# Splitting the merge stage's w_up during the prompt's attention units, in memory shared by address

## The chip, the cores and the metric

The kernel runs on one core of one Trainium2 chip. The metric is the device time of one execution in microseconds (us); the median of several runs is compared. A core has five engines that run their own instruction streams and wait for each other by semaphores: PE (TensorE, matmuls), ACT (ScalarE), DVE (VectorE), POOL (GpSimd) and SP (SyncE, which here only issues DMAs). On each engine instructions run strictly in the order in which they were written.

## The reference

One layer of a bidirectional encoder over two requests, a sample of 1024 tokens and a prompt of 256 (1280 together), model width 1024:

```
h = rms_norm(x, g_mix);  proj = h @ w_in
o_attn = gqa_attention(aq, ak, av, ...) @ w_attn_up          # 8 heads of 64, 2 key heads, softmax
o_gla  = gla_branch(lq, lk, lv, lr, ...) @ w_gla_up          # gated linear attention, chunks of 64
merged = sigmoid(gate_a) * o_attn + sigmoid(gate_l) * o_gla
x = x + merged @ w_out
x = x + expert_choice_ffn(rms_norm(x, g_moe), ...)           # router, top-k, 16 experts
x = x + sigmoid(rms_norm(x, g_ple) @ w_ple_gate) * (p @ w_ple_proj);  y = rms_norm(x, g_final)
```

The change is about `w_attn_up` and `w_gla_up`, which the kernel stacks to one matrix `w_up` of 1024x1024, and about the moment at which it is brought into the form that the matmuls use.

## The kernel before

Matmuls with weights are made of three products, since each float is split into a high part (a copy rounded to the fp32r type, on ACT) and a low part (the rest, a subtraction on DVE). A `HeldWeights` has both halves of a 1024x1024 matrix in memory (`hi` and `lo`, 32 KB per partition each). A `Splitter` fills them in four pieces of 256 columns: `load` (L186) issues the DMA of a raw piece, 1 MB, from SP; `high` (L194) is the ACT copy, which waits for the load; `low` (L199) is the DVE subtraction, which waits for the copy; `wait_piece(eng, n)` waits until piece n is done, which also says that its raw buffer is free.

The stages run one after the other, with a barrier of all engines between them: norm and token-major projections, rope and feature-major projections, the **joint stage** (`stage_attention_beside_gla`), the **merge stage** (`stage_merge`), the experts, and the last stage.

**The joint stage** runs softmax attention in 80 units (token tile t of 10, head h of 8; units 0 to 63 are the sample's, 64 to 79 the prompt's, which see 256 keys only). Its loop is written out for each engine. In unit u PE transposes the probabilities (`turn`, L904), computes the scores of unit u+1 (`scores`, L895) and the product with v (`pv`, L914); ACT copies the transposed probabilities out (`evict`, L1034) and computes the exponentials of unit u+1 (`exp`, L1027); DVE takes the row maximum (L1189) and scales the result (L1194, L1197); every second unit a pair of heads is transposed (L921) and copied out (`evict_out`, L1042). Beside it GLA runs as a second program for each engine: each of its steps has a hook, a number of units, and `Beside.upto` writes it into the engine's stream when the attention loop has come to that unit, or that unit and a half. On ACT the hook of a whole unit u lies between `evict(u)` and `exp(u+1)`; on DVE the hook u + 0.5 lies after the scaling of unit u and before the row maximum of unit u+2. GLA's last steps lie in the prompt's units: squares (L1014), a square root (L1020), the normalisation of a pair of chunks (L1167), its transpose (`turn_final`, L877, before `pv` of its unit) and the final product (L1174) up to unit 75.

SP issues the loads of the stage, then piece 0 of w_up into the buffer `early`, then for each token tile the store of its attention output (`store_o`, L748); ahead of the last tile's store it issues twelve stores of GLA's output (`store_final`, L755), and after it eight more.

**The merge stage** goes over the tokens in five chunks of 256. It has w_up and w_out in memory. On SP it loads x (L1310), pieces 1 and 2 of w_up, then gates, piece 3, and the pieces of w_out, each as soon as a buffer (`places`) is free. ACT and DVE split x (L1468, L1527) and then `up` runs for eight feature tiles: 24 matmuls each (L159 to L161), the gate's sigmoid (L1460), products and sum on DVE (L1539, L1541), and its high (L1483) and low part (L1552). PE may be up to two feature tiles ahead of DVE. The rest of w_up and all of w_out are split in between, as `pieces_after` says: after feature tiles 1, 3, 5 and 7, the last two pieces of w_out after tile 7. `out` starts when w_out is whole.

## Time and profile before

| | us |
|---|---|
| median of 3 runs | 2541.5 (2539.59 to 2546.3) |
| the profiled execution | 2543.79 |
| span of its profile | 2542.0 |
| joint stage in it | about 650 to 1108 |
| first chunk of the merge stage up to `out` | 1108 to 1156 |

The span is the time from the first to the last instruction in the trace; 1.8 us lie around it. Times in the rows below are microseconds from the start of the span. In a row of the timeline stand start, duration, engine, line, operation, output<-inputs, the number of instructions merged into it, and in brackets how long the engine was idle before it and what ended that.

### The profile page before, as it was taken

To read this page: it belongs to the slowest core of one execution; us is meant where nothing else is said; L and a number is where in the kernel's file an instruction comes from. 1 tells how busy PE (TensorE), PEld (TensorE's weight loads), DVE (VectorE), ACT (ScalarE), POOL (GpSimd) and SP (SyncE) were. 2 spreads that over 40 slices of the span, in tenths; PEclk is the share of its full clock that TensorE was granted. 3 is DMA by queue.
4 is the path that set the end of the run, shared out by engine and by line. 5 is a ranking of instruction groups with operands and counts; after the bars stand their busy time and mean duration, and the time that the engine had idled before them with its cause. 6 is when DMAs were issued, how large, how long until landed. Compare 5 with 4: busy or idle time off the path is not lost. (4 is left out here: it accounts for less than half of the span.)

```text
span 2542.0 us, 36848 instructions
## 1 busy us (share of the span) xinstructions
PE 2261.0 (89%) x15323; PEld 2079.6 (82%) x15323; DVE 901.8 (35%) x1735; ACT 673.5 (26%) x1327; POOL 355.5 (14%) x278
## 2 busy tenths in 40 slices
PE   5997999997778888867998589999999999999698
PEld 5996888885566677757887489999999999999576
DVE  4205750002567754444357711121111111112354
ACT  4211221113544455543333101000111000112354
POOL 0111222112055521000000000000100100002100
PEclk9998999997888898869999689999999999999799
DMA  4213332213000020064321377777787776774321
GB/s 134 96 63 111 127 131 85 91 52 121 13 13 13 13 67 14 23 198 150 117 100 67 142 279 253 238 250 252 266 282 240 244 265 240 256 271 122 97 74 62
DMA packets 175422, 357.88 MB, mean 141 GB/s; under 512 B 9632, under 2 KB 51232, under 8 KB 172960
## 3 DMA queue, kind: packets, MB, share of 16 engines
q1 hardware_dynamic: 154928, 280.75, 31.5%
q0 software_dynamic: 20336, 74.85, 9.5%
q8 instruction: 120, 1.97, 0.3%
q14 instruction: 38, 0.31, 0.0%
HBM read 296.98 MB, written 58.59 MB: 140 GB/s over the span
## 5 line engine op out<-in xcount | busy, mean ns | idle before, releaser
L1882 PE MATMUL ps<-e_x,e_raw 128*128 128x160 f32 x4096 | 563.1, 300 | 1.0 <-DVE e_x L2014 1.0
L1882 PEld LDWEIGHTS ps<-e_x,e_raw 128*128 128x128 f32 x4096 | 559.1, 190 | 1.4 <-DVE e_x L2014 1.4
L1882 PE MATMUL ps<-e_h,e_raw 128*128 128x160 f32 x2048 | 292.7, 299 | 0.0
L1882 PEld LDWEIGHTS ps<-e_h,e_raw 128*128 128x128 f32 x2048 | 281.6, 190 | 0.0
L1189 DVE TENSOR_REDUCE a_stat<-ps 128x1 f32<-128x1024 f32 (+1 forms) x80 | 84.9, 1062 | 330.4 <-PE ps L895 330.4
L1969 ACT ACTIVATE aff_hidden<-ps 128x160 f32<-128x160 f32 x128 | 38.9, 304 | 522.5 <-PE ps L1882 522.5
L914 PEld LDWEIGHTS ps<-v_tok,a_ptr 128*128 128x128 f32 x1088 | 138.9, 205 | 24.8 <-ACT a_ptr L1034 13.8
L600 PE MATMUL ps<-act_hi,w_hi 128*128 128x512 f32 (+1 forms) x600 | 152.4, 362 | 7.5 <-PEq L255 7.5
L914 PE MATMUL ps<-v_tok,a_ptr 128*128 128x64 f32 x1088 | 146.7, 290 | 8.7 <-ACT a_at L1042 4.6
L600 PE MATMUL ps<-act_lo,w_hi 128*128 128x512 f32 (+1 forms) x600 | 150.2, 359 | 0.0
L2021 DVE TENSOR_TENSOR aff_hidden<-ps,aff_hidden 128x160 f32<-128x160 f32 x128 | 41.5, 324 | 305.9 <-ACT aff_hidden L1969 305.9
L600 PE MATMUL ps<-act_hi,w_lo 128*128 128x512 f32 (+1 forms) x600 | 150.0, 358 | 0.0
L904 PE MATMUL ps<-ident,a_p 128*128 128x128 f32 x544 | 94.8, 325 | 31.0 <-ACT a_p L1027 31.0
L600 PEld LDWEIGHTS ps<-act_hi,w_hi 128*128 128x128 f32 x600 | 100.3, 190 | 24.6 <-issue 7.7
L159 PE MATMUL ps<-w_hi,act_hi 128*128 128x256 f32 x400 | 115.2, 288 | 4.6 <-issue 4.6
L159 PE MATMUL ps<-m_xh,w_up_hi 128*128 128x256 f32 x320 | 94.0, 294 | 28.4 <-DVE m_xl L1527 16.6
L600 PEld LDWEIGHTS ps<-act_lo,w_hi 128*128 128x128 f32 x600 | 100.1, 189 | 17.9
L600 PEld LDWEIGHTS ps<-act_hi,w_lo 128*128 128x128 f32 x600 | 100.0, 188 | 17.8
L160 PE MATMUL ps<-w_lo,act_hi 128*128 128x256 f32 x400 | 114.3, 286 | 0.0
L161 PE MATMUL ps<-w_hi,act_lo 128*128 128x256 f32 x400 | 114.3, 286 | 0.0
L1976 ACT ACTIVATE aff_hidden<-ps 128x128 f32<-128x128 f32 x128 | 35.5, 278 | 286.4 <-PE ps L1882 286.0
L2024 DVE TENSOR_TENSOR e_h<-ps,aff_hidden 128x160 f32<-128x160 f32 x128 | 41.5, 325 | 192.6 <-PE ps L1882 192.6
(302 smaller groups left out, 3802.8 us busy)
## 6 DMA issues: line engine op xcount, KB each, us to landing
e_raw<-in_w_gate_e SPq DMA_DIRECT2D x32, 2048.0 KB, 8.0
e_raw<-in_w_up_e SPq DMA_DIRECT2D x32, 2048.0 KB, 12.1
e_raw<-in_w_down_e SPq DMA_DIRECT2D x32, 2048.0 KB, 9.0
w_raw<-in_w_blk SPq DMA_DIRECT2D x18, 1024.0 KB, 5.0
fm_scratch<-fm_out POOLq DMA_DIRECT2D x25, 640.0 KB, 3.2
early<-fm_scratch SPq DMA_DIRECT2D x80, 128.0 KB, 3.6
tm_scratch<-tm_out POOLq DMA_DIRECT2D x50, 128.0 KB, 2.0
n_x<-in_x SPq DMA_DIRECT2D x10, 512.0 KB, 3.6
```

The costliest lines, as they stand in the source:

```text
L159: pe.matmul(out, lh, rh, start=start, stop=False)
L160: pe.matmul(out, lh, rl, start=False, stop=False)
L161: return pe.matmul(out, ll, rh, start=False, stop=stop)
L600: last = pe.matmul(fm_bank[n % 2][:, c, 0:width], w, a[:, k, at:at + width], start=(k == 0 and w is wh and a is ah), stop=(k == KT - 1 and ...
L904: last = pe.transpose(ps_t[:, n * P:(n + 1) * P], p[:, n * P:(n + 1) * P], core.ident[:, :])
L914: last = pe.matmul(ps_o[u % 2], ptr[:, n, :], v_tok[:, a + n, h // G * HD:(h // G + 1) * HD], start=(n == 0), stop=(n == e - a - 1))
L1189: dve.tensor_reduce(s[:, 0:1], ps_s[:, 0:(e - a) * P], AX.X, ALU.max, negate=True).then_inc(A["max_done"], 1)
L1882: last = pe.matmul(ps[:, bank, 0:CAP], raw[slot][:, k, part * P:(part + 1) * P], src[:, k, :], start=(k == 0), stop=(k == KT - 1))
L1969: act.activation(sig[:, half, :], ps[:, half, 0:CAP], ACT.Sigmoid).then_inc(S["sig"], 1)
L1976: act.activation(yt_s[:, half, :], ps[:, 4 + half, 0:CAP_S], ACT.Copy).then_inc(S["yt_read"], 1)
L2021: dve.tensor_tensor(sig[:, half, :], ps[:, half, 0:CAP], sig[:, half, :], ALU.mult).then_inc(S["silu"], 1)
L2024: dve.tensor_tensor(h[:, ft, :], ps[:, 2 + half, 0:CAP], sig[:, half, :], ALU.mult).then_inc(S["hid"], 1)
```

## The change

Three things change together.

- `Region` is one block of 80 KB per partition, `shared`. The activations of the first two stages (`act_hi`, `act_lo`) fill it. In the joint stage GLA's `g_turn1`, `g_qk`, `g_att` and `g_b` lie in it, at 0, 20, 40 and 60 KB. `w_up_hi` and `w_up_lo` take its first 64 KB, and the merge stage's two raw places the last 16 KB. So w_up may be written once GLA has no more use for these tiles: `high` of piece 0 waits for the last output product (`out_mm`), `low` for the last squares (`sq_done`).
- All four pieces of w_up are split inside the joint stage: `high` at the hooks of units 69, 71, 73 and 75, `low` half a unit later. All use the one raw buffer `early`. SP issues the load of piece 1 ahead of the store of tile 8, when piece 0 is done; those of pieces 2 and 3 behind the twelve GLA stores, when pieces 1 and 2 are done.
- The merge stage has w_up whole when it starts. Its two raw places take pieces 0 and 1 of w_out at once, and w_out is split after feature tiles 0, 2, 4 and 6 of the first chunk.

GLA's ACT steps from the squares on are written as a sorted list of hooks instead of a loop, in the same order as before.

```diff
-        qk = sb("g_qk", [P, 2, HP, T])
+        planes = lambda name, n: shared.place(name, n * 2 * FLAT, [P, 2, HP, T])
+        qk = planes("g_qk", 1)
-        bcum = sb("g_b", [P, 2, HP, T])
-        att = sb("g_att", [P, PAIRS, GLA_H, P])
-        turns = [sb(f"g_turn{b}", [P, 2, HP, T]) for b in range(2)]
+        bcum = planes("g_b", 3)
+        att = shared.place("g_att", 2 * 2 * FLAT, [P, PAIRS, GLA_H, P])
+        turns = [sb("g_turn0", [P, 2, HP, T]), planes("g_turn1", 0)]
...
+        split_at = lambda n: out_at(TWOS - 1, 3) + 2 + 2 * n
...
             for t in range(NT):
+                if t == NT - 2:
+                    split_up.wait_piece(sp, 0)
+                    split_up.load(sp, 1)
                 if t == NT - 1:
                     for n in range(BATCH):
                         store_final(n)
+                    for n in (1, 2):
+                        split_up.wait_piece(sp, n)
+                        split_up.load(sp, n + 1)
                 store_o(t)
...
+                def split(n):
+                    if n == 0:
+                        act.wait_ge(S["out_mm"], TWOS)
+                    split_up.high(act, n)
...
+                items += [(split_at(n), split, (n,)) for n in range(KT // 2)]
...
+                def split(n):
+                    if n == 0:
+                        dve.wait_ge(S["sq_done"], TWOS)
+                    split_up.low(dve, n)
...
+                items += [(split_at(n) + 0.5, split, n) for n in range(KT // 2)]
...
-def stage_merge(core, top, w_up, split_up, early):
+def stage_merge(core, top, w_up, shared, early):
...
-        pieces_after = lambda c, ft: {1: [(split_up, 3)], 3: [(split_out, 0)], 5: [(split_out, 1)],
-                                      7: [(split_out, 2), (split_out, 3)]}.get(ft, []) if first_pass(c) else []
+        pieces_after = lambda c, ft: {0: [(split_out, 0)], 2: [(split_out, 1)], 4: [(split_out, 2)], 6: [(split_out, 3)]}.get(ft, []) if first_pass(c) else []
...
-            for n in (1, 2):
-                split_up.load(sp, n)
+            for n in (0, 1):
+                split_out.load(sp, n)
...
-            split_up.wait_piece(sp, 0)
             load_gates(0, range(0, 4))
-            split_up.wait_piece(sp, 1)
-            split_up.load(sp, 3)
...
-            split_up.wait_piece(sp, 2)
-            split_out.load(sp, 0)
-            load_gates(0, range(4, 6))
-            split_up.wait_piece(sp, 3)
-            split_out.load(sp, 1)
-            load_gates(0, range(6, 7))
             split_out.wait_piece(sp, 0)
             split_out.load(sp, 2)
-            load_gates(0, range(7, 8))
+            load_gates(0, range(4, 6))
             split_out.wait_piece(sp, 1)
             split_out.load(sp, 3)
+            load_gates(0, range(6, 8))
...
-                if isinstance(c, int) and c == 0:
-                    split_up.high(act, 0)
...
-                if first_pass(c):
-                    split_up.high(act, 1)
-                    split_up.high(act, 2)
...
-                if c == 0:
-                    split_up.low(dve, 0)
...
-                if first_pass(c):
-                    split_up.low(dve, 1)
-                    split_up.low(dve, 2)
```

ACT in the joint stage, from `evict(71)` to `exp(74)`, before (`a_ptr` is the evicted tile, `a_p` the exponentials, `a_at` the copied pair of heads):

```order
L1034 ACTIVATE a_ptr<-ps 128x256 [waits a_pv_done,a_t_done]
L1027 ACTIVATE a_p,a_total<-ps,a_stat 128x256 [waits a_t_done,a_o_done,a_max_done]
L1034 ACTIVATE a_ptr<-ps 128x256 [waits a_pv_done,a_t_done]
L1042 ACTIVATE a_at<-ps 128x128 [waits a_ot_done]
L1027 ACTIVATE a_p,a_total<-ps,a_stat 128x256 [waits a_t_done,a_o_done,a_max_done]
```

The same place of ACT now:

```order
L1067 ACTIVATE a_ptr<-ps 128x256 [waits a_pv_done,a_t_done]
L210 ACTIVATE w_up_hi<-early 128x8x256 [waits m_up_loaded1]
L1060 ACTIVATE a_p,a_total<-ps,a_stat 128x256 [waits a_t_done,a_o_done,a_max_done]
L1067 ACTIVATE a_ptr<-ps 128x256 [waits a_pv_done,a_t_done]
L1075 ACTIVATE a_at<-ps 128x128 [waits a_ot_done]
L1060 ACTIVATE a_p,a_total<-ps,a_stat 128x256 [waits a_t_done,a_o_done,a_max_done]
L1067 ACTIVATE a_ptr<-ps 128x256 [waits a_pv_done,a_t_done]
L210 ACTIVATE w_up_hi<-early 128x8x256 [waits m_up_loaded2]
```

The copy of a piece, with its wait for the piece's load, has come between an eviction and the next unit's exponentials, in every second unit.

SP's queue at the end of the joint stage, from the store of tile 8 on, before:

```order
L748 DMA up_in_scratch<-a_at 128x4x128 [waits a_ot_read] x9
L755 DMA up_in_scratch<-g_turn 128x2x128 [waits g_s_final]
L755 DMA up_in_scratch<-g_turn 128x2x128 x3
L755 DMA up_in_scratch<-g_turn 128x2x128 [waits g_s_final]
L755 DMA up_in_scratch<-g_turn 128x2x128 x3
L755 DMA up_in_scratch<-g_turn 128x2x128 [waits g_s_final]
L755 DMA up_in_scratch<-g_turn 128x2x128 x3
L748 DMA up_in_scratch<-a_at 128x4x128 [waits a_ot_read]
```

And now:

```order
L765 DMA up_in_scratch<-a_at 128x4x128 [waits a_ot_read] x8
L202 DMA early<-in_w_up 128x8x256 [waits m_up_split1]
L765 DMA up_in_scratch<-a_at 128x4x128 [waits a_ot_read]
L772 DMA up_in_scratch<-g_turn 128x2x128 [waits g_s_final]
L772 DMA up_in_scratch<-g_turn 128x2x128 x3
L772 DMA up_in_scratch<-g_turn 128x2x128 [waits g_s_final]
L772 DMA up_in_scratch<-g_turn 128x2x128 x3
L772 DMA up_in_scratch<-g_turn 128x2x128 [waits g_s_final]
L772 DMA up_in_scratch<-g_turn 128x2x128 x3
L202 DMA early<-in_w_up 128x8x256 [waits m_up_split1] x2
L765 DMA up_in_scratch<-a_at 128x4x128 [waits a_ot_read]
```

One load has come ahead of the store of tile 8 and two behind the twelve GLA stores, each of them waiting for `m_up_split1`, the count of finished pieces.

ACT in the first chunk of the merge stage, around the last feature tiles, before:

```order
L194 ACTIVATE w_out_hi<-m_place 128x8x256 [waits m_out_loaded1]
L1460 ACTIVATE early<-early 128x512 [waits r_rt_done0]
L1483 ACTIVATE m_mh<-early 128x256 [waits m_s_sum0]
L1483 ACTIVATE m_mh<-early 128x256 [waits m_s_sum1]
L194 ACTIVATE w_out_hi<-m_place 128x8x256 [waits m_out_loaded2]
L194 ACTIVATE w_out_hi<-m_place 128x8x256 [waits m_out_loaded3]
```

And now:

```order
L210 ACTIVATE w_out_hi<-m_place_9677 128x8x256 [waits m_out_loaded2]
L1487 ACTIVATE early<-early 128x512 [waits r_ms_done1]
L1505 ACTIVATE m_mh<-early 128x256 [waits m_s_sum1]
L1487 ACTIVATE early<-early 128x512 [waits r_rt_done0]
L1505 ACTIVATE m_mh<-early 128x256 [waits m_s_sum0]
L210 ACTIVATE w_out_hi<-m_place_9676 128x8x256 [waits m_out_loaded3]
L1505 ACTIVATE m_mh<-early 128x256 [waits m_s_sum1]
```

The last piece of w_out is now copied ahead of the last feature tile's high part, and only one instead of two pieces lies at the end.

## Rows read from the trace of the kernel before

**Rows 1.** Windows: engines' busy us (instructions), then PE's clock, DMA share, GB/s.

```profile
1065.00:1100.00 35.00, 26.61 (x117) 23.18 (x115) 18.76 (x52) 14.42 (x43) 0.00 (x0) 0.52 0.19 53
...
1146.00:1156.00 10.00, 0.05 (x1) 0.09 (x1) 7.71 (x10) 4.81 (x5) 0.00 (x0) 0.63 0.30 105
```

**Rows 2.** Timeline of ACT, units 69 to 72 of the joint stage.

```profile
1067.14 0.21 ACT L1020 ACTIVATE g_stat<-g_stat 128x16 f32<-128x16 f32 x1
...
1068.66 0.47 ACT L1027 ACTIVATE a_p<-ps,a_stat 128x256 f32<-128x256 f32 x1
...
1072.67 0.38 ACT L1034 ACTIVATE a_ptr<-ps 128x256 f32<-128x256 f32 x1 [1.22 <-PE ps L904]
1074.36 0.47 ACT L1027 ACTIVATE a_p<-ps,a_stat 128x256 f32<-128x256 f32 x1 [1.30 <-DVE a_stat L1189]
1074.73 0.19 ACT L1027 ACTIVATION_READ_ACCUMULATOR a_p<-ps,a_stat 128x1 f32 x1
...
1077.01 0.28 ACT L1042 ACTIVATE a_at<-ps 128x128 f32<-128x128 f32 x1 [0.26 <-PE ps L921]
```

**Rows 3.** Line L199 in the merge stage: duration of `low` (ns min/median/max).

```profile
L199 DVE TENSOR_TENSOR w_up_lo<-m_place,w_up_hi x3: 2292/2293/2293, 1118.4 to 1129.5; 128x2048 fp32r<-128x2048 f32 x3
```

**Rows 4.** Line L194 in the merge stage: duration of `high` (ns min/median/max).

```profile
L194 ACT ACTIVATE w_up_hi<-m_place x3: 1900/1911/1913, 1116.5 to 1127.5; 128x2048 fp32r<-128x2048 f32 x3
```

**Rows 5.** Timeline of DVE, around the hooks 69.5 and 71.5.

```profile
1069.57 0.68 DVE L1167 TENSOR_TENSOR g_diff<-g_diff,g_stat 128x512 f32<-128x512 f32 x1
...
1077.60 0.42 DVE L1189 TENSOR_REDUCE a_stat<-ps 128x1 f32<-128x256 f32 x1
```

**Rows 6.** Timeline of PE: `turn` of units 72, 74 and 76.

```profile
1075.69 0.64 PE L904 MATMUL ps<-ident,a_p 128*128 128x128 f32 x2
...
1083.09 0.63 PE L904 MATMUL ps<-ident,a_p 128*128 128x128 f32 x2
...
1090.47 0.64 PE L904 MATMUL ps<-ident,a_p 128*128 128x128 f32 x2
```

**Rows 7.** DMA issues: KB each, median us to landing; the stretch 1145 to 1148.

```profile
m_place<-in_w_out SPq DMA_DIRECT2D x1, 1024.0 KB, 5.2
```

**Rows 8.** DMA issues of the whole span.

```profile
m_place<-in_w_out SPq DMA_DIRECT2D x4, 1024.0 KB, 6.2
...
m_place<-in_w_up SPq DMA_DIRECT2D x3, 1024.0 KB, 7.9
```

**Rows 9.** Timeline of SP: the store of tile 8 and the twelve GLA stores.

```profile
1077.31 0.36 SPq L748 DMA_DIRECT2D up_in_scratch<-a_at  x1
1077.71 6.41 SPq L755 DMA_DIRECT2D up_in_scratch<-g_turn  x12
```

**Rows 10.** Timeline of ACT: exponentials of units 74 and 76, eviction of unit 75.

```profile
1081.75 0.47 ACT L1027 ACTIVATE a_p<-ps,a_stat 128x256 f32<-128x256 f32 x1 [1.30 <-DVE a_stat L1189]
...
1087.45 0.38 ACT L1034 ACTIVATE a_ptr<-ps 128x256 f32<-128x256 f32 x1 [1.45 <-PE ps L904]
...
1089.13 0.47 ACT L1027 ACTIVATE a_p<-ps,a_stat 128x256 f32<-128x256 f32 x1 [1.30 <-DVE a_stat L1189]
```

**Rows 11.** Timeline of ACT: the high part of x in the merge stage.

```profile
1113.48 1.91 ACT L1468 ACTIVATE m_xh<-m_x 128x2048 fp32r<-128x2048 f32 x1 [3.42 <-DMA m_x<-up_in_scratch]
```

**Rows 12.** Timeline of PE: first matmul of `up`, of feature tile 7, of `out`.

```profile
1117.77 0.58 PE L159 MATMUL ps<-m_xh,w_up_hi 128*128 128x256 f32 x1 [16.56 <-DVE m_xl L1527]
...
1139.53 0.35 PE L159 MATMUL ps<-m_xh,w_up_hi 128*128 128x256 f32 x1 [1.05 <-DVE early L1539]
...
1155.95 0.77 PE L159 MATMUL ps<-w_out_hi,m_mh 128*128 128x512 f32 x1 [10.43 <-DVE w_out_lo L199]
```

**Rows 13.** Timeline of DVE: last feature tile's steps and the last two pieces.

```profile
1147.38 0.68 DVE L1539 TENSOR_TENSOR early<-ps,early 128x512 f32<-128x512 f32 x1
...
1150.80 4.71 DVE L199 TENSOR_TENSOR w_out_lo<-m_place,w_out_hi 128x2048 fp32r<-128x2048 f32 x2 [1.95 <-ACT w_out_hi L194]
1155.42 0.42 DVE L1552 TENSOR_TENSOR m_ml<-early,m_mh 128x256 fp32r<-128x256 f32 x1
```

More of the change, by code:

```diff
@@ L137, in release_old, with __init__, place @@
         self.old = []
+class Region:
+    def __init__(self, nc, mem, name, words):
+        self.nc, self.words = nc, words
+        self.offset = nc.sbuf_base
+        mem.enter_context(nc.sbuf_tensor(name, [P, words], F32))
+    def place(self, name, at, shape, dt=F32):
+        words = 1
+        for n in shape[1:]:
+            words *= n
+        assert at + words <= self.words
+        return self.nc.alloc_sbuf_tensor_at(name, shape, dt, offset=self.offset + 4 * at)
 def hold(pool):
@@ L633, in upto, with stage_attention_beside_gla @@
             self.next = next(self.program, self.END)
-def stage_attention_beside_gla(core, kh, kl, v_tok, q2, split_up, spare):
+def stage_attention_beside_gla(core, kh, kl, v_tok, q2, shared, split_up, spare):
     nc, io = core.nc, core.io
@@ L1006, in gla, with square, root @@
                     yield ST_AT + 1 + 3 * (h + 1)
-                for n in range(TWOS):
-                    yield two_out(n) + 1
-                    act.wait_ge(S["out_read"], 2 * n + 2)
-                    for i, (a, h) in enumerate(TWO):
-                        if i == 4:
-                            yield two_out(n) + 1.5
+                def square(n, i):
+                    if i == 0:
+                        act.wait_ge(S["out_read"], 2 * n + 2)
+                    for a, h in TWO[4 * i:4 * i + 4]:
                         col = (2 * n + a) * GLA_H + h
                         last = act.activation(squares[:, 2 * n + a, h, :], out[:, 2 * n + a, h, :], ACT.Square, accum_out=stat[:, 0, col:col + 1])
-                    last.then_inc(S["sq_done"], 1)
-                    if n + 1 in (BATCH, TWOS):
-                        b = (BATCH, TWOS).index(n + 1)
-                        yield rt_at(b)
-                        act.wait_ge(S["ms_done"], b + 1)
-                        act.activation(stat[:, 2, batch[b]], stat[:, 1, batch[b]], ACT.Sqrt).then_inc(S["rt_done"], 1)
+                    if i == 1:
+                        last.then_inc(S["sq_done"], 1)
+                def root(b):
+                    act.wait_ge(S["ms_done"], b + 1)
+                    act.activation(stat[:, 2, batch[b]], stat[:, 1, batch[b]], ACT.Sqrt).then_inc(S["rt_done"], 1)
+                def split(n):
+                    if n == 0:
+                        act.wait_ge(S["out_mm"], TWOS)
+                    split_up.high(act, n)
+                items = [(two_out(n) + 1 + i / 2, square, (n, i)) for n in range(TWOS) for i in range(2)]
+                items += [(rt_at(b), root, (b,)) for b in range(2)]
+                items += [(split_at(n), split, (n,)) for n in range(KT // 2)]
+                for hook, emit, args in sorted(items, key=lambda item: item[0]):
+                    yield hook
+                    emit(*args)
             def exp(u):
@@ L1268, in stage_merge @@
         aff = top.aff
-        places = [early[:, :, :]] + [sb(f"m_place{n}", [P, KT, WB])[:, :, :] for n in (1, 2)]
-        split_up.pieces = [piece[:3] + (places[(0, 1, 2, 1)[n]],) for n, piece in enumerate(split_up.pieces)]
-        w_up.place(core, mem, "w_up")
+        places = [early[:, :, :]] + [shared.place(f"m_place{n}", (2 * D + (n - 1) * WB) * KT, [P, KT, WB])[:, :, :] for n in (1, 2)]
         w_out = HeldWeights(io["w_out"])
@@ L2255, in program @@
                 early = early_mem.enter_context(nc.sbuf_tensor("early", [P, KT, WB], F32))
+                shared = Region(nc, early_mem, "shared", 2 * KT * T)
                 w_up = HeldWeights(io["w_up"])
+                w_up.hi, w_up.lo = (shared.place(f"w_up_{half}", n * KT * D, [P, KT, D], F32R) for n, half in enumerate(("hi", "lo")))
                 split_up = Splitter(core, "m_up", [(w_up, slice(0, KT), slice(c * WB, (c + 1) * WB), early[:, :, :])
@@ L2263, in program @@
                     with ExitStack() as act_mem:
-                        ah = act_mem.enter_context(nc.sbuf_tensor("act_hi", [P, KT, T], F32R))
-                        al = act_mem.enter_context(nc.sbuf_tensor("act_lo", [P, KT, T], F32R))
+                        ah, al = (shared.place(f"act_{half}", n * KT * T, [P, KT, T], F32R) for n, half in enumerate(("hi", "lo")))
                         ring = WeightRing(core, act_mem)
```

6 lines of the change are left out of this document (2 added, 4 removed).

## The prediction

> **What bounds the kernel now.** I read the windows first [rows 1]. From 1065 to 1100, the prompt's units, no engine is full: DVE is busy 18.76 of 35 us, ACT 14.42, and PE's 26.61 are at a granted clock of 0.52, the lower of its two levels (1.2 GHz). Such a stretch is set by a chain of waits from engine to engine, not by an engine's work. From 1146 to 1156, at the end of the merge stage's first chunk, PE does nothing and DVE is busy 7.71 of 10 us. So the change takes work from a place where some of it is waited for, and puts it where the engines have idle time, but idle time inside a chain.
>
> The timelines then show the places. In the prompt's units ACT's exponentials wait for DVE's row maximum (1.30 us idle ahead of unit 72's) and its evictions for PE [rows 2]. In the merge stage PE's first matmul at 1117.77 waits for the low part of x, and that chain begins with x's transfer: ACT idles 3.42 us for it although piece 0 has been copied before [rows 11, 12]. So w_up does not hold the start of `up`; x does. What w_up costs is further on: it keeps the raw buffers, ACT and DVE, so that two pieces of w_out are left for the end of the chunk, and `out` starts 10.43 us after the last matmul of `up` [rows 12, 13].
>
> **The joint stage: what four splits cost there.** A copy takes 1.91 us on ACT [rows 4], a subtraction 2.29 us on DVE [rows 3]. ACT's copy stands between `evict(u)` and `exp(u+1)`, and PE's next transpose needs that exp. If a piece's load has not landed, ACT waits with everything behind it, exp first. And the loads can't be early: there is one raw buffer, and the next load goes out only when the piece before it is through DVE. I follow the shift of PE's `turn` against before, piece by piece.
>
> Piece 0 (hook 69) was loaded long ago. ACT there runs without idle time from the square root at 1067.14 through the table load to the exp at 1068.66 [rows 2], so the copy goes straight on the path: shift 1.9 us. DVE's part ends next. It can start when the normalisation of its unit is done, at 1070.2 [rows 5], and ends at 1072.5 (from here on I leave the thousand out: 72.5).
>
> Piece 1 (hook 71): SP issues its load at about 72.5. How long does it take? The nearest row is a 1 MB load of w_out with no other traffic, 5.2 us [rows 7]; the median of the four such loads is 6.2, that of three of w_up, which share the queues, 7.9 [rows 8]. Nothing else moves here, so 5.2: it lands at 77.7. ACT was there after `evict(71)`, at 1072.67 + 0.38 [rows 2] + 1.9, that is 74.95, and idles 2.75 us. Copy to 79.6, exp(72) at 79.65 instead of 74.36, later by 5.3. In the old trace the exp ended at 74.93 with its accumulator read and `turn(72)` began at 75.69 [rows 6], so 0.75 us is slack: shift 4.55. The subtraction ends at 81.95 and the row maximum behind it starts 4.4 later than its 77.60 [rows 5], which is inside that shift.
>
> Piece 2 (hook 73): its load stands behind the store of tile 8 and twelve GLA stores. These start after the pair of heads is copied out (77.01) and SP needs from 77.31 to 84.12 for them [rows 2, 9]. All this moves by 4.55, so the load is issued at 88.7. It queues behind the last stores' data, so I take 6.2: landing at 94.9. Copy to 96.8, exp(74) at 96.85 instead of 81.75 [rows 10], later by 15.1; less the slack, `turn(74)` (83.09 before [rows 6]) is later by 14.35. This piece alone adds 9.8 us, because of the 6.8 us that SP issues ahead of its load.
>
> Piece 3 (hook 75): its load goes out when piece 2's subtraction is done, at 99.2, and lands at 104.4. ACT was there after `evict(75)`, 87.45 + 0.38 + 14.35 = 102.2 [rows 10]. Copy to 106.3, exp(76) at 106.35 instead of 89.13, later by 17.2, `turn(76)` (90.47 before) by 16.5.
>
> Behind that nothing is new, the last subtraction hides up to 0.3 us as piece 1's did, and the stage ends **16.5 us later**. Of these some 6.5 are the work itself (1.9 for piece 0, about 1.5 for each other: 2.29 on DVE ahead of the row maximum less 0.75 of slack), 10 are ACT waiting for loads.
>
> The Trainium skill, "DMA: Bandwidth & Descriptors", section "Anatomy of one DMA", fits a transfer (issued from GpSimd) by 2.0 us plus bytes over 436 GB/s; that is 4.4 us for 1 MB, below this trace's shortest, 5.2. By its figure each of three landings would be 0.8 us (piece 2's 1.8) sooner and the total 3.4 us lower; I keep to the row.
>
> Lower end of this cost: loads in no time leave the 6.5 us of work. Higher end: each load takes 7.9 [rows 8], 2.7 + 1.7 + 2.7 = 7.1 more, 23.6 us.
>
> **The merge stage: what comes back.** The chain x load, xh, xl is as before, and w_out's two loads behind x take the place of w_up's two: first matmul at the same distance from the stage's start, no gain. In `up` PE had small waits for DVE, 1.05 us ahead of feature tile 7 [rows 12], since a subtraction of 2.29 us holds up a product. Now there is again one split for each two feature tiles, after 0, 2, 4 and 6, so `up` ends about where it ended; as they stand one tile earlier and there is one more ahead of tile 7, I allow 0.7 us for it. The loads of pieces 2 and 3 go out when 0 and 1 are done, about 7 us ahead of their copies, against 6.2: covered.
>
> The tail changes. Before, after the last product (1147.38) came two copies and two subtractions, 4.71 us for the latter, ending at 1155.5, and then the last low part [rows 13]. Now one piece is left there, and it stands ahead of the last product: PE ends `up`; the subtraction, started some 1.2 us later than PE's end, holds DVE for 2.3; then product 0.7, sum 0.4, high part 0.4 and two low parts 0.8: 5.3 us where 10.43 stood. Gain 5.1, less the 0.7: **4.4 us**. Lower end: the one subtraction that has left the tail, 2.3. Higher end: the whole gap but the chain product, sum, high and low part (about 2.3), 8.1.
>
> Where the activations and GLA's tiles lie in memory costs nothing: the instructions and their sizes are the same, and so are the stages before and after.
>
> **Sum.** +16.5 - 4.4 = +12.1 us. The profiled execution took 2543.8 and would take 2555.9; it lies 2.3 above the median of the runs shown, 2541.5, so the forecast for the median is **2553.6**. The least difference that a measurement of this kernel tells from none is 0.3%, 7.6 us.
>
> **Rivals.**
> - *The loads hide.* If the pieces land before ACT asks, only the 6.5 us of work is paid: net +2.1, 2543.6, within 0.3%. For it: ACT has 1.3 us idle in each unit. Against it: a unit pair is 7.4 us and must hold DVE's part, the issue, 5.2 us of transfer and the copy, 11 in all; and piece 2 has 6.8 us of stores ahead.
> - *It ends faster.* The splits vanish in the idle time and the merge stage gives more than its tail: with the work at 6.5 and the gain at its 8.1, 2539.9, still within 0.3%. To be faster by more, joint stage cost would have to be under 0.5 us even at the full gain; that needs ACT's order of instructions not to matter, and decides at the exp behind the copy: if that still starts within 0.75 us of before, this holds. The idle time is there, but the row maximum stands behind DVE's subtraction.
> - *The loads are slow.* 7.9 us each with the stores' traffic around: +23.6 - 4.4 = +19.2, 2560.7. For it: the longer landings of w_up in the merge stage; against it: those had up to two transfers ahead of them.
>
> **How the numbers follow.** Forecast (net +8 to +17): 0.67. Slow loads (above +17): 0.13. Loads mostly hidden (within 7.6 of nothing): 0.15. Faster by over 0.3%: 0.05. The range of 8 in 10 leaves out the worst of both sides: from 2545.5 (net +4, half of the waits gone) to 2561. Faster 0.05, same 0.16, slower 0.79.
>
> **What would show it.** Right: three idle times of ACT ahead of `w_up_hi`, ended by the DMA, of about 2.7, 9 and 2 us; the second load issued right behind twelve stores; the stage's barrier at about 1124.5 instead of 1108.1; in the merge stage a gap of 5 us ahead of `out` instead of 10.43. Wrong: copies that start with no idle time (the loads hid), a gap ahead of `out` that is as before (then a load of w_out or the gates came late), or a first matmul of `up` that lies nearer to the stage's start than before.

## The result and the profile after

The changed kernel takes **2560.7 us** (median of 7 runs, 2552.09 to 2569.33) where the kernel before takes 2542.5 (7 runs of the same chip, 2539.59 to 2546.3). The ratio is 1.0061, 95% interval 1.0045 to 1.0078, so it is slower by 15.5 us (11.4 to 19.8); the two medians by themselves lie 18.2 us apart. The forecast was 2553.6, with a range up to 2561.0: the median lies inside it by 0.3 us. The span of the profiled execution is 2558.9 us, 16.9 more than before.

ACT in the prompt's units of the kernel after, the four copies of w_up's pieces and the exponentials behind two of them (start, duration, engine, line, operation, output<-inputs, and in brackets the idle time ahead and what ended it):

```profile
1068.33 0.21 ACT L1041 ACTIVATE g_stat<-g_stat 128x16 f32<-128x16 f32 x1
1068.45 1.89 ACT L210 ACTIVATE w_up_hi<-early 128x2048 fp32r<-128x2048 f32 x1
1070.37 1.28 ACT L1060 ACT_TABLE_LOAD   x1
1071.66 0.47 ACT L1060 ACTIVATE a_p<-ps,a_stat 128x256 f32<-128x256 f32 x1
...
1078.81 1.91 ACT L210 ACTIVATE w_up_hi<-early 128x2048 fp32r<-128x2048 f32 x1 [2.76 <-DMA early<-in_w_up]
...
1095.26 1.91 ACT L210 ACTIVATE w_up_hi<-early 128x2048 fp32r<-128x2048 f32 x1 [10.12 <-DMA early<-in_w_up]
1097.07 0.46 ACT L1060 ACTIVATE a_p<-ps,a_stat 128x256 f32<-128x256 f32 x1
...
1104.95 1.91 ACT L210 ACTIVATE w_up_hi<-early 128x2048 fp32r<-128x2048 f32 x1 [3.37 <-DMA early<-in_w_up]
1106.77 0.46 ACT L1060 ACTIVATE a_p<-ps,a_stat 128x256 f32<-128x256 f32 x1
```

Three of the four copies find ACT waiting for the load, 2.76, 10.12 and 3.37 us; the first starts at once behind the square root, where before only a table load stood between square root and exp. SP's queue of the same kernel, to the start of the merge stage (issue time, then how long the issues took):

```profile
1073.67 0.37 SPq L202 DMA_DIRECT2D early<-in_w_up  x1
1082.90 0.36 SPq L765 DMA_DIRECT2D up_in_scratch<-a_at  x1
1083.30 6.38 SPq L772 DMA_DIRECT2D up_in_scratch<-g_turn  x12
1089.73 10.16 SPq L202 DMA_DIRECT2D early<-in_w_up  x2
...
1125.27 0.36 SPq L1346 DMA_DIRECT2D m_x<-up_in_scratch  x1
1125.68 2.35 SPq L202 DMA_DIRECT2D m_place<-in_w_out  x2
```

The load of piece 2 goes out at 1089.73, right behind the twelve stores [rows 9], and ACT's copy of it starts at 1095.26, 5.5 us later. The merge stage begins at 1125.27 (x's issue), where before it began at 1108.14; 1.2 us of this difference lie ahead of the change's first step.

In the merge stage, PE's first matmul of `up`, its waits in `up`, and the first matmul of `out`, of after:

```profile
1136.55 0.58 PE L175 MATMUL ps<-m_xh,w_up_hi 128*128 128x256 f32 x1 [18.20 <-DVE m_xl L1547]
...
1147.47 0.39 PE L175 MATMUL ps<-m_xh,w_up_hi 128*128 128x256 f32 x1 [0.67 <-DVE early L1556]
...
1154.50 0.39 PE L175 MATMUL ps<-m_xh,w_up_hi 128*128 128x256 f32 x1 [1.01 <-DVE early L1556]
...
1161.54 0.39 PE L175 MATMUL ps<-m_xh,w_up_hi 128*128 128x256 f32 x1 [1.01 <-DVE early L1556]
...
1169.97 0.77 PE L175 MATMUL ps<-w_out_hi,m_mh 128*128 128x512 f32 x1 [5.30 <-issue]
```

The waits inside `up` are about as before: 0.67, 1.01 and 1.01 us now, 0.46, 0.71 and 1.05 then, the last of them in [rows 12]. The gap ahead of `out` is 5.30 where it was 10.43. DVE and ACT of after show why: one subtraction of w_out is left there, ahead of the last product instead of behind it [rows 13].

```profile
1165.62 2.29 DVE L215 TENSOR_TENSOR w_out_lo<-m_place,w_out_hi 128x2048 fp32r<-128x2048 f32 x1 [1.95 <-ACT w_out_hi L210]
1167.83 0.68 DVE L1556 TENSOR_TENSOR early<-ps,early 128x512 f32<-128x512 f32 x1
1168.54 0.42 DVE L1558 TENSOR_TENSOR early<-early 128x256 f32<-128x256 f32 x1
1168.89 0.99 DVE L1569 TENSOR_TENSOR m_ml<-early,m_mh 128x256 fp32r<-128x256 f32 x2
```

```profile
1169.00 0.42 ACT L1505 ACTIVATE m_mh<-early 128x256 fp32r<-128x256 f32 x1 [3.42 <-DVE early L1558]
```

**A ruler inside the kernel.** Whole executions scatter by 10 to 19 us, also those of the kernel before (2531.73 to 2550.54 in 35 runs beside one of the experiments). So I compare a stretch that holds all that the change touches, from **A**, ACT's square root of 128x16 in unit 69, over **B**, SP's issue of x at the start of the merge stage, and **C**, the first matmul of `up`, to **D**, the first matmul of `out`. Before, the rows give A = 1067.14, B = 1108.14, C = 1117.77 and D = 1155.95 [rows 2, 11, 12]; x is the time from B to ACT's copy `m_xh`. All in us:

| kernel | A to B | x | B to C | B to D | A to D |
|---|---|---|---|---|---|
| before | 41.00 | 5.34 | 9.63 | 47.81 | 88.81 |
| before, second trace | 40.19 | 5.61 | 9.90 | 47.95 | 88.14 |
| after | 56.94 | 6.99 | 11.28 | 44.70 | 101.64 |
| after, second trace | 56.53 | 6.86 | 11.15 | 44.82 | 101.35 |
| load2_first | 50.92 | 6.99 | 11.28 | 45.71 | 96.63 |
| loads_early | 45.80 | 7.17 | 11.46 | 45.10 | 90.90 |
| work_only | 45.77 | 6.68 | 10.97 | 44.95 | 90.72 |
| out_splits_late | 56.41 | 6.91 | 11.19 | 47.54 | 103.95 |
| loads_after_x | 56.42 | 6.64 | 10.93 | 45.17 | 101.59 |
| at_the_seam | 41.05 | 6.66 | 10.95 | 45.38 | 86.43 |
| pad_act | 56.59 | 7.18 | 11.47 | 44.91 | 101.50 |
| pad_dve | 57.43 | 6.51 | 10.80 | 44.25 | 101.68 |
| pad_pe | 56.93 | 5.52 | 9.81 | 43.80 | 100.73 |
| seam_pad_pe | 40.25 | 5.49 | 9.78 | 43.60 | 83.85 |

Two traces of one kernel agree within 0.8 us here. The 0.8 us between the two of before lie ahead of the exp of unit 73, which starts 10.91 us behind A in the first and 10.11 us in the second; both values come back in other kernels (10.92 in at_the_seam, 10.10 in seam_pad_pe), so I give differences of A to B against both where it matters. The change costs 12.8 us (13.2 between the second traces): +15.9 before B, -3.1 behind it. The rest of the 16.9 us between the two profiled spans lies where the kernels do the same: 1.2 ahead of A, 2.9 behind D.

### The profile page after: what moved, and what is told of

Its sections match the earlier page's. It is cut to its first block and busy times, and to the rows that moved or that the text cites. A ratio compares the mean times of both kernels' runs of the same rounds, so it can differ in the third digit from the quotient of the medians.

```text
span 2558.9 us, 36816 instructions
## 1 busy us (share of the span) xinstructions
PE 2265.2 (89%) x15323; PEld 2081.7 (81%) x15323; DVE 902.1 (35%) x1735; ACT 673.2 (26%) x1327; POOL 355.2 (14%) x278
## 5 line engine op out<-in xcount | busy, mean ns | idle before, releaser
L927 PEld LDWEIGHTS ps<-ident,a_p 128*128 128x128 f32 x544 | 72.3, 165 | 60.1 <-ACT a_p L1060 52.4
L175 PE MATMUL ps<-m_xh,w_up_hi 128*128 128x256 f32 x320 | 94.2, 294 | 30.1 <-DVE m_xl L1547 18.2
```

Source lines behind the costliest of these rows:

```text
L175: pe.matmul(out, lh, rh, start=start, stop=False)
L927: last = pe.transpose(ps_t[:, n * P:(n + 1) * P], p[:, n * P:(n + 1) * P], core.ident[:, :])
```

## The experiments

The kernels are changes to the kernel after, unless said otherwise.

**The change once more, with more runs.** No edit.

> The changed kernel itself, run beside the others. Theory (ACT waits for the loads of pieces 1 to 3, one raw buffer, stores ahead of piece 2's load): joint stage 16 us longer than before, merge stage up to its first output product 3 us shorter, so 2553 to 2562, and in the profile the same three waits of ACT for the loads, 2.8, 10.1 and 3.4 us, each within 1 us. Rival (the loss is spread over the kernel or lies in the last stage, as the 2.7 us between the last experts and the end of the profiled run suggest): the three waits vary by several us and the last stage is again 2 to 3 us longer than before.

2556.8 us (12 runs, 2545.0 to 2561.87) against 2542.7 (35 runs), ratio 1.0051 (1.003 to 1.0073). ACT waits 2.76, 9.96 and 3.10 us. The 13 us of the stretch lie inside both intervals; the 18 us between the first medians did not need a cause of their own. Behind D this trace takes 1387.2 us, the two of before 1386.1 and 1386.5, so the 2.9 us that the first trace had lost there did not come again in full.

**Piece 2's load ahead of the twelve stores.**

```diff
                 if t == NT - 1:
+                    split_up.wait_piece(sp, 1)
+                    split_up.load(sp, 2)
                     for n in range(BATCH):
                         store_final(n)
-                    for n in (1, 2):
-                        split_up.wait_piece(sp, n)
-                        split_up.load(sp, n + 1)
+                    split_up.wait_piece(sp, 2)
+                    split_up.load(sp, 3)
```

> One move on SP: the load of piece 2 is issued ahead of the twelve GLA stores instead of behind them. Theory (SP's issue order is the largest single part): the 10.1 us wait of ACT ahead of piece 2's copy falls to about 3.5, since the load goes out 6.4 us earlier; the others stay; 6 to 7 us less than the changed kernel. Rival (the transfers are slow because they share the DMA engines with the stores): the load then shares them with the stores behind it, lands later than 5.4 us after issue, and less than 3 us are won.

2551.5 us (10 runs), ratio 1.0044 (1.0024 to 1.0064). ACT's three waits are 2.73, 4.54 and 2.93 us, and A to B is 50.92, 5.8 us less than the 56.7 of after's two traces. So 5.6 of the 10.1 us of the middle wait were made by the load's place in SP's queue; the rest is the load itself behind the one raw buffer. The wait didn't shrink by the whole 6.4 us of the stores, and the gain is just under the 6 to 7 us that I had expected: the load goes out 6.4 us earlier but takes longer, with the stores behind it. SP and ACT of load2_first:

```profile
1079.13 0.51 SPq L202 DMA_DIRECT2D early<-in_w_up  x1
1079.68 7.61 SPq L772 DMA_DIRECT2D up_in_scratch<-g_turn  x12
```

```profile
1085.51 1.91 ACT L210 ACTIVATE w_up_hi<-early 128x2048 fp32r<-128x2048 f32 x1 [4.54 <-DMA early<-in_w_up]
```

From issue to copy it is 6.4 us instead of 5.5, and the twelve stores take SP 7.61 us instead of 6.38.

**All loads early.** The last 16 KB of the region, which hold the merge stage's places later, become two more raw buffers; SP waits until GLA has done with them and issues the three loads ahead of tile 8's store, the third when piece 0 is done.

```diff
+        raws = [split_up.pieces[0][3]] + [shared.place(f"g_raw{n}", (2 * D + (n - 1) * WB) * KT, [P, KT, WB])[:, :, :] for n in (1, 2)]
+        split_up.pieces = [piece[:3] + (raws[(0, 1, 2, 0)[n]],) for n, piece in enumerate(split_up.pieces)]
...
                 if t == NT - 2:
-                    split_up.wait_piece(sp, 0)
+                    sp.wait_ge(S["out_mm"], TWOS)
+                    sp.wait_ge(S["sq_done"], TWOS)
                     split_up.load(sp, 1)
+                    split_up.load(sp, 2)
+                    split_up.wait_piece(sp, 0)
+                    split_up.load(sp, 3)
...
-                    for n in (1, 2):
-                        split_up.wait_piece(sp, n)
-                        split_up.load(sp, n + 1)
```

> Pieces 1 and 2 get raw buffers of their own in the last 16 KB of the shared region (free once GLA's last squares are done), and SP issues both loads ahead of the store of tile 8; piece 3's load follows when piece 0 is done. The places of the splits in the units stay. Theory: no wait for a load is left; what remains in the joint stage is the work, 1.9 us for piece 0 and some 1.5 for each other, 6.5 in all instead of 16; time 9 to 10 us below the changed kernel, 2 to 4 above before. Rival (the copies and subtractions in the units are free, as each engine has over 1 us idle in a unit, and only the waits cost): joint stage within 1.5 us of before, kernel 2 to 4 us faster than before.

2545.1 us (10 runs), ratio 1.0014 (0.9994 to 1.0033), not told from before. No copy waits for a load any more, and A to B is 45.80: 4.8 us above before (5.6 above its second trace), 10.9 below the mean of after's two. Splitting in the joint stage costs some 5 us by its work, and 11 us more by one raw buffer and the load's place in one queue.

**The work without the loads.** Pieces 1 to 3 are not loaded, their copies take what is in the buffer; three quarters of w_up are wrong.

```diff
-                if t == NT - 2:
-                    split_up.wait_piece(sp, 0)
-                    split_up.load(sp, 1)
...
-                    for n in (1, 2):
-                        split_up.wait_piece(sp, n)
-                        split_up.load(sp, n + 1)
...
-                    split_up.high(act, n)
+                    if n == 0:
+                        split_up.high(act, n)
+                    else:
+                        w, k_, c_, raw = split_up.pieces[n]
+                        act.activation(w.hi[:, k_, c_], raw, ACT.Copy).then_inc(split_up.high_done, 1)
```

> Pieces 1 to 3 of w_up are not loaded: their copies and subtractions take piece 0's raw data again, at their places in units 71, 73 and 75, so three loads are left out and w_up is wrong in 768 columns. Theory (the prediction's price for the bare work, 1.9 + 3 x 1.5 = 6.4 us in the joint stage): the stretch from the square root in unit 69 to the stage's end is 5 to 6.5 us longer than before's 41.0, as in the kernel with early loads (45.8). Rival (the loads' traffic in that kernel made part of its 4.8 us): this one is shorter than 45.8 by 1 us or more.

2548.8 us (8 runs) against 2544.8 (14), ratio 1.0012 (0.9989 to 1.0035). A to B is 45.77, the same as in loads_early within 0.03 us, and 4.8 us above before (5.6 above its second trace), where I had expected 5 to 6.5 and the prediction had 6.5. So in loads_early the transfers themselves were wholly hidden, and this difference is ACT's copies and DVE's subtractions. Counted from A, the exponentials that stand behind the copies start so late:

| exp of unit | before | work_only | after |
|---|---|---|---|
| 70 | 1.52 | 3.33 (+1.8) | 3.33 (+1.8) |
| 72 | 7.22 | 9.42 (+2.2) | 12.30 (+5.1) |
| 74 | 14.61 | 18.35 (+3.7) | 28.74 (+14.1) |
| 76 | 21.99 | 26.22 (+4.2) | 38.44 (+16.5) |

From row to row work_only falls back by a further 0.4, 1.5 and 0.5 us, and by 0.5 behind the last: 3.0 us for the three later pieces together, where I had 1.5 for each. (A row lies between a copy and the subtraction that belongs to it, so the steps can't be put down to single pieces.)

The table also shows what the waits cost. ACT's three waits of after add up to 16.25 us, but after lies only 11.2 us above work_only at B. The first cost its whole length (the exp of unit 72 is 2.9 us later than in work_only, the wait 2.76), the second 7.5 of 10.12 and the third 1.8 of 3.37; behind the third another 1.0 comes back. Part of the work's own cost is paid during a wait: the exps of units 73, 75 and 77 wait 2.97, 2.19 and 1.59 us for DVE in work_only, and 0.54 each in after.

**The splits of w_out back at feature tiles 3, 5 and 7.** Two of them stand at the end again, as before; SP's loads of the gates are reordered to allow it.

```diff
-        pieces_after = lambda c, ft: {0: [(split_out, 0)], 2: [(split_out, 1)], 4: [(split_out, 2)], 6: [(split_out, 3)]}.get(ft, []) if first_pass(c) else []
+        pieces_after = lambda c, ft: {3: [(split_out, 0)], 5: [(split_out, 1)], 7: [(split_out, 2), (split_out, 3)]}.get(ft, []) if first_pass(c) else []
```

> The changed kernel with w_out's pieces split after feature tiles 3, 5, 7 and 7 as before, and the gates' loads in an order that allows it. Theory (what the merge stage wins comes from the one split that has left its tail): the gap ahead of the first output product goes from 5.3 back to about 10.4 us, the stage up to there takes 4 to 5 us more than the changed kernel's 44.7, that is about 49, even above before's 47.8 because x is later. Rival (the gain comes from w_up's splits being gone from the start of the stage): 46 or less.

2555.1 us (5 runs), ratio 1.0054 (1.0026 to 1.0082). B to D is 47.54, 2.8 us more than after. PE's waits of this kernel behind its first matmul:

```profile
1155.67 0.39 PE L175 MATMUL ps<-m_xh,w_up_hi 128*128 128x256 f32 x1 [0.67 <-DVE early L1556]
1172.19 0.77 PE L175 MATMUL ps<-w_out_hi,m_mh 128*128 128x512 f32 x1 [10.51 <-DVE w_out_lo L215]
```

The gap ahead of `out` is back at 10.51 us. I had expected B to D at about 49 if this gap were all, and 46 or less if the gain came from w_up's splits being gone from the start of the stage; 47.54 lies between, and both have a part. From C to D it is 38.18 us before, 36.35 here and 33.42 in after. With the gap as before, 1.8 us are won: w_up's splits are gone from `up`, whose waits are only 0.67 us in all here, 2.22 before. The other 2.9 us are the earlier splits of w_out: 5.2 us less gap, paid for in part by 2.0 us more of waits inside `up` (2.69 in after).

**w_out's loads behind x.** In all traces with the shared region x had come 6.6 to 7.2 us after its issue, where I had counted on the 5.34 of before. The nearest suspect were the loads and gates that SP issues right behind it.

```diff
+            sp.wait_ge(S["first_x_in"], 16)
             for n in (0, 1):
                 split_out.load(sp, n)
```

> The changed kernel with the first two loads of w_out (and with them the gates) issued only when the first x has landed. Theory (x is late because it shares the DMA engines with what is issued right behind it): x is in ACT's hands 5.3 us or less after its issue instead of 7.0. Rival (x is late for another reason, its place in memory or the time of its own source rows): it stays at 6.5 or more. Either way the gates then come later: the first feature tile's product may wait for them by some us.

2558.9 us (4 runs), ratio 1.0068 (1.0042 to 1.0094). x still takes 6.64 us, with nothing behind it. **This theory fell.** But the trace, now without other traffic, shows what x's transfer looks like. DMA of loads_after_x, 8 us from 1124.2 on (x's issue is at 1124.25), in 40 slices of 0.2 us (busy tenths of the 16 DMA engines, GB/s):

```profile
DMA  0000078989699999999999621000000000000019
GB/s 0 0 0 0 0 82 102 179 159 154 174 287 348 384 364 435 353 364 364 374 358 364 220 77 41 20 26 26 26 20 26 0 0 0 0 0 0 0 36 169
...
q1 hardware_dynamic: 1080, 1.09, 47.7%
q8 instruction: 1, 0.02, 0.8%
```

Most of x has come after 4.5 us; then 1.6 us follow in which the rate falls to 20 to 26 GB/s, about what one DMA engine of 16 moves of the 350 to 380. I read it so that x is there but for one DMA engine's part; the trace doesn't name a packet's engine. And one packet of another queue lies in this stretch, `q8 instruction`.

**Where the packet comes from.** I looked for that packet around B in every trace. In after (window 1127.9 to 1129.4) and in before (1116.3 to 1117.8) it reads (packets, MB, share of 16 engines' time):

```profile
q8 instruction: 1, 0.02, 4.2%
```

```profile
q8 instruction: 1, 0.02, 4.8%
```

4.2% of 16 times 1.5 us is 1.0 us on one DMA engine. In the traces of the kernels with the shared region that had run by then it lies 2.4 to 3.0 us after x's issue; in the two of before 8.3 and 8.5 us after it, when x is there. The theory: it is the fetch of one engine's next instructions, and the change, which moves instructions between stages, has moved it onto x. Three kernels add instructions without use at the start of the joint stage, one engine each:

```diff
+            for i in range(24):
+                act.activation(pad[:, i:i + 1], core.ident[:, i:i + 1], ACT.Copy)
             exp(0)
```

```diff
+            for i in range(24):
+                dve.memset(pad[:, i:i + 1], 0.0)
             row_max(0)
```

```diff
+            for i in range(12):
+                pe.transpose(ps_ot, core.ident[:, :], core.ident[:, :])
             scores(0)
```

> Adds 24 copies of one column each to ACT's instructions at the start of the joint stage, into an unused tile; nothing else. Open question: x of the merge stage lands 6.6 to 7.2 us after its issue in all eight traces of kernels with the shared region, and 5.3 and 5.6 us in the two of the kernel before. The traces show one packet of the instruction queue (0.02 MB, some 1 us on one DMA engine) 2.4 to 3 us after the issue of x in the former, and 8.4 us after it in the latter. Theory (the packet is the fetch of one engine's next instructions, it falls on x's transfer because the change has moved instructions, and it holds up the part of x that shares its DMA engine): if it is ACT's, 24 instructions more shift it some 15 to 25 us earlier, no packet lies in x's transfer, and x is copied 5.3 to 5.6 us after its issue. Rival (another engine's fetch, or x is late for another reason): packet at 2.5 to 3 us and x at 6.6 to 7.0 us as before.

> The same with 24 memsets of one column on DVE instead of ACT's copies. Theory for DVE: the packet of the instruction queue moves some 10 to 20 us earlier and x is copied 5.3 to 5.6 us after its issue. Rival: packet at 2.5 to 3 us, x at 6.6 to 7.0 us.

> The same with 12 transposes of the identity (24 instructions of PE with the weight loads) ahead of the first scores. Theory for PE: the packet of the instruction queue moves some 5 to 10 us earlier and x is copied 5.3 to 5.6 us after its issue. Rival: packet at 2.5 to 3 us, x at 6.6 to 7.0 us. If neither of the three moves it, the fetch is SP's or POOL's.

| kernel | packet against x's issue | x |
|---|---|---|
| after | +3.0 | 6.99 |
| pad_act | +3.2 | 7.18 |
| pad_dve | +1.2 | 6.51 |
| pad_pe | -8.5 | 5.52 |
| before | +8.5 | 5.34 |

(One run each: 2558.4, 2551.1 and 2546.1 us; single whole times tell nothing here.) ACT's leave it where it was and DVE's move it by 2 us instead of 10 to 20; only PE's move it out of x's way, by 11.5 us where I had 5 to 10, and with it x's delay goes: 5.52 us, as before. DMA of pad_pe, window 1104 to 1106, where the packet now lies alone (one slice is 0.05 us):

```profile
DMA  0000000000000009000000000000000000000000
GB/s 0 0 0 0 0 0 0 0 0 0 0 0 0 0 0 328 0 0 0 0 0 0 0 0 0 0 0 0 0 0 0 0 0 0 0 0 0 0 0 0
```

So x's delay goes with the place of this packet, and PE's instructions move it; that it is PE's instruction fetch is what fits. Why the change itself moved it from 8.5 us behind x's issue to 3.0 I can't say. What the packet shows, 1.0 us on one DMA engine, is less than the 1.5 us by which x is late; the rest I can't tell from the trace. Of the delay 0.9 us arrive at D (B to D 44.70 and 43.80).

**A version that leaves the units alone.** Pieces 0 and 1, loaded early as in loads_early, are split behind the last unit; piece 2 at the start of the merge stage while x comes; piece 3 behind `m_xl`. w_out's splits stay at 0, 2, 4 and 6.

```diff
-                items += [(split_at(n), split, (n,)) for n in range(KT // 2)]
+                items += [(ANY, split, (n,)) for n in range(2)]
...
-            for n in (0, 1):
-                split_out.load(sp, n)
+            split_up.load(sp, 3)
+            split_up.wait_piece(sp, 2)
+            split_out.load(sp, 0)
...
+                if first_pass(c):
+                    split_up.high(act, 2)
```

> The region and the early loads are kept, no split stands in a unit: pieces 0 and 1 are split behind the last unit of the joint stage, while its last stores drain (6.6 us in which ACT and DVE were idle before), piece 2 at the start of the merge stage while x is on its way, piece 3 behind the low part of x while PE does its first feature tile. w_out's splits stay after feature tiles 0, 2, 4 and 6. Theory (costs come from the place in the chain, not from the work): joint stage within 1 us of before, merge stage up to its first output product 3 to 4 us shorter, kernel 2538 to 2541 where before gives 2542.5. Rival: the extra load in the merge stage's start makes x or the gates later by as much as is won, within 1 us of before.

2538.6 us (12 runs), ratio 0.9989 (0.9967 to 1.001): not told from before by its time. In the stretch it is 1.7 to 2.4 us shorter than before's two traces. A to B is 41.05, and 41.00 in the trace of before whose exp of unit 73 comes at the same distance from A, so the two splits behind the last unit cost nothing there. B to D is 2.4 to 2.6 us shorter, less than the 3 to 4 that I had expected; x is late here too, 6.66 us. ACT of at_the_seam:

```profile
1097.49 1.90 ACT L210 ACTIVATE w_up_hi<-early 128x2048 fp32r<-128x2048 f32 x1
1099.29 1.90 ACT L210 ACTIVATE w_up_hi<-g_raw 128x2048 fp32r<-128x2048 f32 x1
1104.29 1.91 ACT L210 ACTIVATE w_up_hi<-g_raw 128x2048 fp32r<-128x2048 f32 x1 [3.09 <-PEq L665]
1110.93 1.91 ACT L1500 ACTIVATE m_xh<-m_x 128x2048 fp32r<-128x2048 f32 x1 [4.73 <-DMA m_x<-up_in_scratch]
```

The copies of pieces 0 and 1 run while SP still issues the last stores, the third while x comes: three places where ACT had waited anyway.

**Both together**: at_the_seam with pad_pe's transposes.

> at_the_seam with the 12 transposes of pad_pe ahead of the first scores, to see whether what the two runs gave adds up. In pad_pe the packet of the instruction queue had left x's transfer (9 us ahead of x's issue instead of 3 us behind it), x was copied 5.52 us after its issue instead of 7.0, and the first product with w_out came 0.9 us sooner. Theory: packet ahead of x here too, x at 5.5 instead of 6.66, and from the last square root to the first product with w_out 85.3 us (at_the_seam 86.43, before 88.81 and 88.14), 3 us less than before; the 12 transposes themselves cost about 3 us at the start of the joint stage if nothing hides them, so the whole time is within 0.2% of before (2 us above to 4 below). Rival (x is late in this order for the load of piece 2 behind it): x at 6.7 and 86.4 us.

The packet lies 8.5 us ahead of x's issue again, x is 5.49 us and A to D 83.85, 4.3 to 5.0 us less than before. I had expected 85.3 and 3 us; some 0.8 of what is more lies ahead of unit 73, as in the second trace of before. The whole time is 2542.8 (12 runs) against 2541.8 (17), ratio 1.0003 (0.9983 to 1.0023). The stretch gives rather more than expected and the whole shows none of it: a gain of 0.2%, less what the transposes cost ahead of A, is inside what these runs can tell. No version beats the kernel before by a time that could be measured.

## Why the prediction was right, and where it was off

The direction and the mechanism held, and so did the range, the last with luck: the first median is 2560.7, 0.3 us inside its end, while the second set of runs gives 2556.8. Step by step, by its own terms:

- **Piece 0: 1.9 us.** Measured 1.81 (exp of unit 70). Right.
- **Piece 1: ACT idle 2.75, shift of the exp 5.3.** Measured 2.76 and 5.1. The landing of 5.2 us [rows 7] was the right row: from SP's issue to ACT's copy it was 5.1 us. (It was not the shortest of that trace, as the prediction says: its page has 18 loads of 1 MB of `w_raw` at a median of 5.0.)
- **Piece 2: idle about 9, exp 15.1 later, load behind twelve stores.** 10.12 and 14.1. The order was right, and load2_first shows it by removing it. The transfer was a little shorter than my 6.2 (5.5), though the stores' data stood ahead of it; so here too rows 7 was nearer than the median in rows 8.
- **Piece 3: idle 2, exp 17.2 later.** 3.37 and 16.5. ACT was there 33.3 us behind A instead of 35.1, since the work had cost less, and waited the longer for a load that landed within 0.7 us of where I had it.
- **The joint stage, +16.5.** Measured +15.9. The sum hit, its two parts less so: I took **6.5 us of work and 10 of waiting**, and the runs show **4.8 and 11** (5.6 and 11 against the second trace of before). That the errors cancel isn't all chance: where ACT stands waiting for a load, less work only makes the wait longer. The work term was mis-sized: "about 1.5 for each other" piece should have been about 1. I charged DVE's 2.29 us in full against the row maximum, less 0.75 of slack. In work_only the exp of the odd unit behind a subtraction does come 4 us late (unit 73: 14.92 us from A, 10.91 before), but the units behind it make up a part.
- **The merge stage, -4.4.** Measured -3.1. The gap ahead of `out` came out at 5.30 us where 5.3 was forecast, but that is luck: the prediction's own terms (1.2, 2.3, 0.7, 0.4, 0.4 and 0.8) add up to 5.8. In the trace the subtraction starts 0.95 us behind PE's end, not 1.2, and the last high part (ACT at 1169.00) runs beside a low part on DVE and adds next to nothing. `up` itself became 0.4 us longer, where I had allowed 0.7. From C to D the stage became 4.8 us shorter (38.18 to 33.42; without the packet, in pad_pe, 34.0). What failed is "the chain x load, xh, xl is as before": x came 1.65 us later, and 0.9 of that was left at D. pad_pe, where x is in time, has B to D at -4.0.
- **No gain at the first matmul of `up`.** Right in kind: w_up whole at the start gave nothing at this point, since x sets it. In fact C lies 1.65 us further from B than before.
- **Sum +12.1.** In the stretch +12.8 and +13.2. In whole times +15.5 (11.4 to 19.8) and, with more runs, +13.0 (7.6 to 18.6).
- **The lower end of the range.** It was given as net +4, "half of the waits gone"; half of the 10 us makes +7, so this end was wider than its reason.
- **A figure of the Trainium skill.** Three loads of 1 MB came to ACT 5.1 to 5.5 us after SP began to issue them. The Trainium skill, "DMA: Bandwidth & Descriptors", section "Anatomy of one DMA", has a formula for DMAs issued from GpSimd, which as an estimate gives 4.4 us; by it the total would be 3.4 us lower. These loads are SP's, and the measurement decides for the row.

The rivals: *the loads hide* is what loads_early builds, and it gives what was worked out for it (within 0.3%: 2545.1 against 2543.6). It has three raw buffers; with one, each load waits until the piece before it is through. *The loads are slow* (7.9 us each) had 2560.7 us, the very number that the first median gives, and fell all the same: no load for which ACT waited took more than 6.4, even in load2_first, and the stretch is at +12.8, not +19.2. A whole time alone would have pointed to the wrong one. *It ends faster* fell at the point that I had named: the exp behind the copy started 5.1 us late, not 0.75.

## What to carry to other kernels

Before moving work into idle time, ask whose idle time it is. Idle time in a chain of short waits takes little more work (here some 5 us for four splits of 4.2 us each on two engines), and a wait for a DMA put in front of the chain's next link costs much of its length on top (11 us for waits of 16.25); 11 of the 16 us were one buffer and a place in SP's queue. The same work behind the last unit, where ACT waits for stores and then for x, cost nothing that the stretch shows. And in a kernel whose runs scatter by 10 us, a change of 2 is read from a stretch between two fixed instructions, not from the whole time.

## What the runs showed of the hardware

- **Packets of the instruction queue go over the DMA engines beside the data.** The page of before lists 120 packets of a queue of its own (and 38 of 8 KB in a second one, q14):

```profile
q8 instruction: 120, 1.97, 0.3%
```

  That is 16 KB each, one in 21 us, and the one looked at kept a DMA engine for 1 us. It is nothing in the whole span, but x was 1 to 1.7 us late in the ten traces of fourteen where such a packet fell on its transfer, and in time in the other four. The reading that fits the tail in loads_after_x: a transfer spread over the engines has landed only when the last of them is through. 24 instructions added to PE some 500 us earlier moved the packet, in both kernels that had them.
- **The time ahead of A goes with the clock that a run is granted.** The attention units up to A, in the two traces of before (window, its length, then busy us and counts of PE, weight loads, DVE, ACT and POOL, PE's clock, DMA share, GB/s):

```profile
594.00:1067.00 473.00, 394.34 (x3154) 331.46 (x3153) 278.26 (x408) 245.76 (x396) 143.03 (x38) 0.88 0.09 31
```

```profile
594.00:1059.00 465.00, 385.72 (x3153) 325.28 (x3152) 278.24 (x408) 245.78 (x396) 142.31 (x38) 0.89 0.09 31
```

  The same units with the same instructions take 473 and 465 us at a mean granted clock of 0.88 and 0.89, and PE's busy time falls by 8.6 us. A comes 8.3 us sooner, of the 8.5 us by which the spans differ; and of the seven runs of after, the one at 0.934 over the whole took 2552.95 us and the one at 0.925 took 2569.33. So the scatter of whole times goes with the clock in the main; that the clock is its cause is what fits, no run sets it. (The first scores are at 587; the table ahead of the prediction has 650 for the start of the joint stage, on which nothing rests.)
- **SP's issues took longer behind large loads.** Twelve stores of 128 KB took SP 6.38 us with no 1 MB load ahead of them and 7.61 directly behind one. The eight gate loads of the merge stage took 4.49 us before (5.67 in its second trace), where SP had paused 1.6 to 1.8 us behind two loads of 1 MB, and 7.66 after, directly behind two such loads.
